# A two-layer RWKV-7 and convolution step: first stage tile by tile, and constant matmuls at waits of TensorE

### Which function is being tuned?

```python
xx = xprev - x
xr, xw, xk, xv, xa, xg = (x + xx * mix[m] for m in range(6))
r = xr @ wr
w_log = -jax.nn.softplus(-(w0 + jnp.tanh(xw @ w1) @ w2)) - 0.5
k = xk @ wk
v = xv @ wv
...
a = jax.nn.sigmoid(a0 + (xa @ a1) @ a2)
g = jax.nn.sigmoid(xg @ g1) @ g2
...
kk = heads(k * k_k)
kk = kk / jnp.maximum(jnp.sqrt(jnp.sum(kk * kk, axis=-1, keepdims=True)), 1e-12)
k = k * (1 + (a - 1) * k_a)
decay = jnp.exp(-jnp.exp(heads(w_log)))
rh, kh, vh = heads(r), heads(k), heads(v)
y, s_new = _wkv7_scan(s0, rh, decay, kh, vh, -kk, kk * heads(a))
...
out = ((y + bonus).astype(x.dtype) * g) @ wo
```

```python
x = x + _rmsnorm(m, p['norm_gain'][i, 1])
h = _rmsnorm(x, p['norm_gain'][i, 2])
f, fb = _conv_ffn(h, st_ffn[i], p['ffn_w_in'][i], p['ffn_dw_w'][i], p['ffn_dw_b'][i], p['ffn_w_out'][i])
x = x + _rmsnorm(f, p['norm_gain'][i, 3])
```

### What does the change do?

The first stage is reordered. The norm's sum is made by eight accumulating matmuls on a tile of ones that GpSimd fills (boot). Each tile is normalised, shifted and mixed for the keys before the next one; the two low-rank inputs are no longer mixed: the product with h and the product of xx with weights that ScalarE scaled (wam) are added in PSUM. Key norms are collected for four tiles in 8 rows, inverted once for four tiles, and spread over the partitions by a matmul (key_scale). Projections are cut into halves with other work between, and v0 and v1 run among the key matrices. Regions of PSUM are assigned by hand. The piece r3 has a slot in the staging area of the key matrices, and the loads on SyncE's queue are reordered. 38 small matmuls surround the norm, and 14 matmuls on constants stand at five places in later stages. TensorE:

```diff
-            pe.wait_ge(sm["con_in"], 16)
-            pe.wait_ge(sm["sq_sum"], KT - 1)
-            full(halves("norm", cc("mean", P), sq[:, 0, 0:W1], True, True))
+            def stay_warm(count):
+
+                for _ in range(count):
+                    pe.matmul(ps[:, at("k0"):at("k0") + P], boot[:, 0:P], boot[:, 0:P], start=True, stop=True)
+
+            pe.wait_ge(sm["boot_ready"], 2)
+            stay_warm(WARM[0])
+            for kt in range(KT):
+                pe.wait_ge(sm["x_sq"], kt + 1)
+                ins = halves("norm", boot[:, 0:P], sq[:, kt, 0:W1], kt == 0, kt == KT - 1)
+            full(ins)
+            stay_warm(WARM[1])
...
-            for n in range(2):
-                projection("k", n, xk, W1, 0)
-            need("l0")
...
-            for j, (src, first) in enumerate(((xw, KT), (xa, 2 * KT))):
-                for kt in range(KT):
-                    pe.wait_ge(sm["mixed"], first + kt + 1)
-                    ins = halves("lwa", wa1[:, kt, LW * j:LW * j + LW], src[:, kt, 0:W1], kt == 0, kt == KT - 1, slice(LW * j, LW * j + LW))
+            for kt in range(KT):
+                ends = kt == 0, kt == KT - 1
+                pe.wait_ge(sm["h_ready"], kt + 1)
+                halves("lwa", wa1[:, kt, :], hx[:, kt, 0:W1], kt == 0, False)
+                pe.wait_ge(sm["mixed"], kt + 1)
+                k0 = halves("k0", w0[:, kt, 0:P], xk[:, kt, 0:W1], *ends)
+                k1 = halves("k1", w0[:, kt, P:2 * P], xk[:, kt, 0:W1], *ends)
...
+                pe.wait_ge(sm["wam_ready"], 2 * kt + 2)
+                ins = halves("lwa", wam[:, kt, :], xx[:, kt, 0:W1], False, ends[1])
             full(ins)
...
-            for n in range(KT):
-                lora2(n)
-                key_sums(n)
-                if n + 2 < KT:
-                    projection("k", n + 2, xk, W1)
-                if n >= 2:
-                    key_matrix(n - 2)
...
+            pe.wait_ge(sm["con_in"], 16)
+            first_half(2)
+            key_sums(0)
+            lora2(0)
+            second_half(2)
...
+            first_half(7)
+            key_sums(6)
+            key_scale(2)
+            key_scale(3)
+            second_half(7)
+            pe.wait_ge(sm["pads_zero"], 6)
+            key_matrix(0)
+            key_matrix(1)
+            key_sums(7)
+            first_half(0, "v", xv)
+            key_matrix(2)
+            key_matrix(3)
+            for n in (4, 5, 6):
+                key_scale(n)
+            second_half(0, "v", xv)
+            key_matrix(4)
+            key_scale(7)
+            first_half(1, "v", xv)
+            key_matrix(5)
+            key_matrix(6)
+            second_half(1, "v", xv)
+            key_matrix(7)
             decode_matrix()
...
+            def keep_warm(count, at_):
+
+                for _ in range(count):
+                    pe.matmul(ps[:, at_:at_ + 512], ident, con[:, 0:512], start=True, stop=True)
+
...
+            keep_warm(4, turn_bank(1))
             turn_x(0)
             ffn(0)
+            keep_warm(2, turn_bank(1))
             turn_x(1)
...
+            pe.wait_ge(sm["gcm_ready"], 2)
+            keep_warm(3, turn_bank(1))
             pe.wait_ge(sm["conv_part"], 1)
...
             ins.then_inc(sm["var_ready"], 1)
+            keep_warm(2, 3072)
             for i in range(4):
...
                 down(f"c{i}", i, 2 * i, 2, cvo, KT)
+            keep_warm(3, turn_bank(0))
             turn_x(2)
             ffn(1)
```

SyncE's queue:

```diff
-            for i in range(INDEX["v2"], INDEX["r2"]):
-                weights(i)
+            weights(INDEX["r1"])
+
+            eng.wait_ge(sm["prod_out"], 16 * KT)
+            weights(INDEX["r3"])
+            weights(INDEX["r2"])
+            weights(INDEX["l2"])
...
-            weights(INDEX["r2"])
             eng.wait_ge(sm["tri_zero"], 1)
+            load(Wt, a["head_rows"][:, 0], sm["head_rows_in"])
+            load(bias_row, a["head_rows"][:, 1], sm["head_rows_in"])
             inverses(0)
             inverses(1)
-            weights(INDEX["r3"])
-            weights(INDEX["l2"])
             inverses(2)
             inverses(3)
...
-            for i in range(PHASE1, FIRST_LATE):
-                weights(i)
-
+
+            eng.wait_ge(sm["chunk_full"], CT_OF[f"CX{U_GROUPS - 1}"] + 1)
+            weights(PHASE1)
             eng.wait_ge(sm["s_done"], 1)
             store(out["s_wkv"], S[0][:])
-            for i in range(IN_SCAN):
-
-                eng.wait_ge(sm["chunk_full"], CT_OF[f"S{i + 2}"] + 1)
-                weights(FIRST_LATE + i)
+            for i in range(1, RING1 + IN_SCAN):
+
+                eng.wait_ge(sm["chunk_full"], CT_OF[f"S{i - 1}"] + 1)
+                weights(PHASE1 + i)
```

More of the change, by code:

```diff
@@ L75 @@
 POOL_TILE = KT - 1
-POOL_XX = 3
+WARM = (16, 22)
+KEY_GROUPS = 2
+PER_KEY = KT // KEY_GROUPS
 ROW_PARTS = 2
@@ L167, in constants @@
     put("mean", np.full((P, P), 1.0 / D))
-    put("head", i[:, None] // HS == i[None, :] // HS)
+    put("sel", i[:, None] // HS + 2 * PER_KEY - 2 == np.arange(4 * PER_KEY - 2))
     put("upto", s[:, None] <= t)
@@ L232, in slot @@
                 return base[:, s * PW:(s + 1) * PW]
+            if s == STAGED:
+                return early[:, EARLY["mats"]:EARLY["mats"] + PW]
             o = SMALL2["late"] + (s - RING1) * PW
@@ L378, in build @@
         inv_in = [sem(f"inv_in{i}") for i in range(U_GROUPS)]
-        w_in = [sem(f"w_in{i}") for i in range(RING2)]
+        w_in = [sem(f"w_in{i}") for i in range(RING2 + 1)]
         xt_in = [sem(f"xt_in{i}") for i in range(4)]
@@ L470, in _ @@
                 load(xT[:, 2 * j:2 * j + 2, 0:W1], a["xT"][:, 2 * j:2 * j + 2], xt_in[j])
+            load(par[:], a["par"], sm["par_in"])
+            for i in range(RING1 - 1):
+                weights(i)
             load(con[:], a["con"], sm["con_in"])
-            load(par[:], a["par"], sm["par_in"])
-            for i in range(RING1):
-                weights(i)
+            weights(RING1 - 1)
             load(S[0][:], a["state"], sm["state_in"])
             load(fhist[:], a["fhist"], sm["hist_in"])
-            for i in range(RING1, INDEX["v2"]):
+            for i in range(RING1, INDEX["v1"]):
                 weights(i)
-            eng.wait_ge(sm["newest_ready"], 1)
+            for name, tile in (("v1", "A1"), ("v2", "A3"), ("v3", "A4"), ("r0", "v2")):
+                eng.wait_ge(sm["full"], TI_OF[tile] + 1)
+                weights(INDEX[name])
+            eng.wait_ge(sm["newest_ready"], 2)
             store(out["shift"], newest[:])
-            for i in range(INDEX["v2"], INDEX["r2"]):
-                weights(i)
+            weights(INDEX["r1"])
[3 more added lines that the diff above has]
+            weights(INDEX["l2"])
             eng.wait_ge(sm["inv_vec"], 1)
@@ L559, in need, with projection @@
                 pe.wait_ge(w_in[SLOT[i]], 16 * (USE[i] + 1))
-            pe.wait_ge(sm["con_in"], 16)
-            pe.wait_ge(sm["sq_sum"], KT - 1)
-            full(halves("norm", cc("mean", P), sq[:, 0, 0:W1], True, True))
-            def projection(kind, n, src, cols, mixed=None):
+            def stay_warm(count):
[8 more added lines that the diff above has]
+            stay_warm(WARM[1])
+            def projection(kind, n, src, cols, kts=range(KT)):
                 name = f"{kind}{n}"
                 w = piece(f"{kind}{n // 2}", KT, 2 * P)
-                need(f"{kind}{n // 2}")
-                begin(name)
-                for kt in range(KT):
-                    if mixed is not None:
-                        pe.wait_ge(sm["mixed"], mixed + kt + 1)
+                if kts[0] == 0:
+                    need(f"{kind}{n // 2}")
+                    begin(name)
+                for kt in kts:
                     lhs = w[:, kt, P * (n % 2):P * (n % 2) + P]
@@ L579, in projection, with first_half, second_half @@
                         ins = halves(name, lhs, src[:, kt, 0:W1], kt == 0, kt == KT - 1)
-                full(ins)
+                if kts[-1] == KT - 1:
+                    full(ins)
+            def first_half(n, kind="k", src=xk):
+                projection(kind, n, src, W1, range(KT // 2))
+            def second_half(n, kind="k", src=xk):
+                projection(kind, n, src, W1, range(KT // 2, KT))
             def lora2(n):
@@ L603, in _ @@
             wa2 = l0[:, KT * P:KT * P + D]
-            begin("lwa")
-            for j, (src, first) in enumerate(((xw, KT), (xa, 2 * KT))):
-                for kt in range(KT):
-                    pe.wait_ge(sm["mixed"], first + kt + 1)
-                    ins = halves("lwa", wa1[:, kt, LW * j:LW * j + LW], src[:, kt, 0:W1], kt == 0, kt == KT - 1, slice(LW * j, LW * j + LW))
+            need("k0")
+            need("l0")
+            w0 = piece("k0", KT, 2 * P)
+            begin("k0")
+            begin("k1")
+            begin("lwa")
+            for kt in range(KT):
[5 more added lines that the diff above has]
```

(151 more changed lines are left out.)

182 lines of the change are left out of this document (89 added, 93 removed).

### What does the profiler show before the change?

One profiled execution on the slowest core, in us unless ns is written; L12 is line 12 of the kernel. 1 busy time (PEld: TensorE's weight loads), 2 busy tenths in 40 slices (PEclk: granted clock), 3 DMA queues, 4 the chain that ended last, 5 costly groups with the idle time before them and its releaser, 6 DMA issues.

```text
span 726.0 us, 13982 instructions; the slowest of 8 cores (716.7 to 726.0 us)
## 1 busy us (share of the span) xinstructions
PE 621.7 (86%) x5932; PEld 459.5 (63%) x5932; DVE 429.2 (59%) x706; ACT 354.7 (49%) x683; POOL 45.5 (6%) x86
## 2 busy tenths in 40 slices
PE   1097999768999869999996999995989686999994
PEld 0074877557889769998964566662559634566661
DVE  2895588884990013444563576766449533577754
ACT  3003486762111225855023676755889153676653
POOL 0200000000000001010400000000028100000000
PEclk9998999959999857999998999998899777999998
DMA  8401022224128770031059599999680026599910
GB/s 250 171 0 59 1 66 67 74 74 132 59 69 172 184 247 3 18 120 61 4 169 346 187 332 328 339 344 342 229 337 1 14 93 255 177 331 334 365 68 30
DMA packets 40154, 117.04 MB, mean 161 GB/s; under 512 B 24479, under 2 KB 24607, under 8 KB 27429
## 3 DMA queue, kind: packets, MB, share of 16 engines
q1 hardware_dynamic: 29728, 113.49, 46.4%
q10 hardware_dynamic: 10365, 2.66, 1.7%
HBM read 112.19 MB, written 4.05 MB: 160 GB/s over the span
## 4 chain that ended last, share of the span: by engine, by line
PE 70%; DVE 15%; ACT 7%; issue 3%; DMA 2%; SPq 2%; ACTq 0%; DVEq 0%
PE ps L553 18%; PE ps L846 12%; PE ps L614 9%; PE ps L878 6%; PE ps L880 6%; PE ps L879 6%; DVE sb_arena L1689 4%; PE ps L865 4%; PE ps L711 2%; PE ps L758 2%; SPq L458 2%; DMA sb_arena<-xT 1%; DVE sb_arena L1643 1%; DMA sb_base<-w 1%; DVE sb_arena L1385 1%
## 5 line engine op out<-in xcount | busy, mean ns | idle before, releaser
L553 PE MATMUL ps<-sb_arena,sb_base 128*128 128x261 f32 (+2 forms) x640 | 142.3, 399 | 24.7 <-DVE sb_arena L1355 18.2
L553 PEld LDWEIGHTS ps<-sb_arena,sb_base 128*128 128x128 f32 (+2 forms) x640 | 114.0, 191 | 50.3 <-issue 28.0
L878 PE MATMUL ps<-sb_w_hi,sb_hT_hi 128*106 128x512 f32 x176 | 79.4, 451 | 4.6 <-ACT sb_hT_hi L1199 4.6
L880 PE MATMUL ps<-sb_w_hi,sb_hT_lo 128*106 128x512 f32 x176 | 71.9, 409 | 0.0
L879 PE MATMUL ps<-sb_w_lo,sb_hT_hi 128*106 128x512 f32 x176 | 71.7, 407 | 0.0
L1643 DVE SCALAR_TENSOR_TENSOR sb_arena<-sb_arena,sb_par 128x106 f32<-128x106 f32 x176 | 44.2, 324 | 21.5 <-ACT sb_arena L1221 21.3
L1570 DVE TENSOR_TENSOR sb_w_lo<-sb_arena,sb_w_hi 128x2048 fp32r<-128x2048 f32 x15 | 34.4, 2293 | 33.5 <-ACT sb_w_hi L1190 33.4
L1190 ACT ACTIVATE sb_w_hi<-sb_arena 128x2048 fp32r<-128x2048 f32 x24 | 45.6, 1908 | 17.1 <-PE ps L880 12.1
L846 PE MATMUL ps<-sb_arena 128*106 128x512 f32 x112 | 50.5, 594 | 2.4 <-DVE sb_arena L1651 2.4
L846 PE MATMUL ps<-sb_base,sb_arena 128*106 128x512 f32 x96 | 46.0, 630 | 4.3 <-ACT sb_arena L1303 3.2
L878 PEld LDWEIGHTS ps<-sb_w_hi,sb_hT_hi 128*106 128x106 f32 x176 | 31.3, 178 | 20.0 <-issue 7.4
(11 more groups left out here) (204 smaller groups left out, 993.3 us busy)
## 6 DMA issues: line engine op xcount, KB each, us to landing
sb_base<-w SPq DMA_DIRECT2D x52, 1024.0 KB, 11.9
sb_arena<-w SPq DMA_DIRECT2D x45, 1024.0 KB, 11.8
sb_arena<-rows SPq DMA_DIRECT2D x1, 2688.0 KB, 18.0
sb_arena<-xT SPq DMA_DIRECT2D x4, 522.0 KB, 8.8
inverse<-sb_arena SPq DMA_DIRECT2D x4, 384.0 KB, 6.0
products<-sb_early ACTq DMA_DIRECT2D x8, 128.0 KB, 2.2
sb_arena<-products ACTq DMA_DIRECT2D x2, 512.0 KB, 4.7
sb_arena<-inverse SPq DMA_DIRECT2D x16, 64.0 KB, 4.7
```

What stands on the lines that cost most here:

```text
L553: ins = pe.matmul(ps[m, o:o + HALF], lhs, rhs[:, HALF * z:HALF * z + HALF], start=start, stop=stop)
L878: pe.matmul(up_bank(u), hT_hi[:, x, :], hi[:, k, :], start=x == 0, stop=False)
L880: ins = pe.matmul(up_bank(u), hT_lo[:, x, :], hi[:, k, :], start=False, stop=x == KT - 1)
```

### What were the times without the change?

| what | value |
|---|---|
| time, median of 2 runs | 750.47 us (740.3 and 760.64) |
| profiled execution, its time | 727.83 us |
| span of its slowest core (core 1) | 726.0 us |
| spans of the 8 cores | 716.7 to 726.0 us |
| mean granted clock of core 1 | 0.923 |
| busy: TensorE, VectorE, ScalarE | 86%, 59%, 49% |
| TensorE busy from 30 to 172 us | about 117 us |
| TensorE waits for all tiles mixed (L553) | 18.2 us, once |
| TensorE waits for key matrices' inputs (L627) | 11.5 us, 4 times |
| seven adds of squares on VectorE (L1335) | 0.71 us each, from 12.37 us on |
| one reciprocal over 522 columns | 3.42 us |
| stores of the inverses issued | 216.40 us |

### What did the forecast say?

It took late projections and waits, then the inversion with SyncE's stores and loads, to bound the way to the scan. 727.8 - 19 - 6 = 703 us profiled, set higher at 712 us for longer timed executions; range 694 to 738.

### Faster or slower?

New time over old: 0.9566, so faster.

| | before | after |
|---|---|---|
| time, median | 756.57 us (10 runs, 724.64 to 775.52) | 709.59 us (11 runs, 693.86 to 713.12) |
| profiled execution, its time | 727.83 us | 693.86 us |
| span of its slowest core | 726.0 us | 692.1 us |
| TensorE busy in that span | 621.7 us | 648.3 us |
| scan starts (first matmul of its state chain) | 275.38 us | 247.26 us |

The ratio of the change to the kernel before is 0.9566, with a 95% interval of 0.9514 to 0.9618. The ratio leaves out executions in which some cores ran at a lower granted clock than usual; the medians include them, so they differ by more (47 us) than the profiled executions do (34 us).

A forecast was written before the change was run, and what follows sets the result against it.

The forecast's parts named there:

- the 9 us that were put on top for longer executions: Whole kernel: timed executions before ran longer (740.3, 760.64 us) than the profiled one, so 703 us was raised to 712 us.
- the 19 us forecast for the way to the scan: Before the scan: its start gains 19 us, about what the key matrices gain.
- The early start: First stage: projections start near 20 us instead of 35.92 us, once the first tile is mixed.
- TensorE's 30 us: First projections: 64 matmuls (30.46 us) run on TensorE while VectorE makes the other tiles.
- The key matrices 18 us earlier: Stretch of the key matrices: the last one ends 18 us earlier, near 150 us.
- 117 + 13 + 7 = 137 us of work: TensorE to the key matrices' end: 117 us stays, plus 13 for two value projections and 7 for scale matmuls.
- the lower clock: TensorE between 36 and 172 us: less time goes to the lower granted clock; no size given.
- The scan gains about what the key matrices gain: Behind the key matrices: inversion, then SyncE's stores and loads set the scan's start, so it gains 19 us.
- VectorE drops eight reciprocals for two: VectorE ahead of the key matrices: two reciprocals replace eight of 3.42 us.
- The constant matmuls, 6 us: Later stages: constants costing 12 us inside waits win back 6 of some 10 us lost to low clock.
- The way to lose: TensorE's new order stalls on ScalarE and VectorE, constants overrun waits at half clock; ends at 755 us; slower 0.06.

### Why was the prediction right in its direction and range, and where its sum went wrong?

**The main cause.** The change wins 28.1 of its 33.9 us before the scan, because TensorE hardly waits there any more. Between 20 us and the scan its idle time falls from 43.4 to 8.1 us, while its work grows only from 212.0 to 219.2 us. Three parts of the change had to come together for it: work of TensorE that starts at the first mixed tile and fills the old waits, fewer reciprocals on VectorE ahead of the key matrices, and the last weight pieces loaded ahead of the inverses. Each part taken back alone costs most of the gain: with all tiles mixed before the first projection the span rises from 692.1 to 714.1 us; with the weight loads back among the inverses to 711.1 us; with six reciprocals given back to VectorE to 711.6 us. The three losses (22.0, 19.0 and 19.5 us) sum to more than twice the 28.1 us, so they are not shares of it. The load order put alone into the kernel before gave a ratio of 1.004; the other two were not tried alone, and neither were the 38 small matmuls around the norm. The other 5.8 us come from the constant matmuls; without them the ratio is 0.9649 instead of 0.9566.

**The total: range right, sum too small, and luck in both.** The prediction forecast 712 us and 703 us for a profiled execution. The median is 709.59 us, inside its range of 694 to 738 us, and the profiled execution took 693.86 us. So 25 us of gain were forecast for it and 34.0 us came. That 712 lies so near the median is the 9 us that were put on top for longer executions, not the sum: 693.86 us lies just outside the range. And the 19 us forecast for the way to the scan joined two errors of opposite sign, 13 us too much up to the key matrices and 23 us left out behind them.

**The early start: right in kind, 3 us too early.** The prediction took seven adds of 0.71 us and a table load of 1.28 us off the norm's chain and put the first projection near 20 us; it came at 23.16 us. Only four of the adds stood behind the last piece of x, which lands at 11.7 us; the other three had run before it:

```profile
8.72 2.34 DVE L1335 TENSOR_TENSOR sb_arena<-sb_arena 128x522 f32<-128x522 f32 x3 [8.72 <-ACT sb_arena L977]
12.37 3.13 DVE L1335 TENSOR_TENSOR sb_arena<-sb_arena 128x522 f32<-128x522 f32 x4 [1.31 <-ACT sb_arena L977]
```

And the matmuls that took their place have 3.81 us on the chain where 2.09 us were before. So the reciprocal starts at 17.17 us instead of 19.91 us and ends at 20.59 us, and the 2.5 us of the first tile follow. The claim that TensorE's 30 us then run while VectorE makes the other tiles holds: no wait over 0.5 us for a tile is left. That this start is paid in full at the scan was shown by delaying it: 15.9 us later at the start, 22.4 us later at the scan. Some 3.8 of the 22.4 us come from matmuls at half pace behind the wait. The kernel before had them too (10 matmul instructions in its first 4.08 us, where the kernel after has 24 in 5 us), so the early start won a little more than its 12.8 us.

**The key matrices 18 us earlier: the step that failed.** The prediction let them end near 150 us; the stretch ended at 167.68 us instead of 172.48 us, 4.8 us earlier. Its own terms do not give 150 us: a start at 20 us and 117 + 13 + 7 = 137 us of work end at 157 us, with no wait at all, and for the rest it counted on the lower clock without a number. Measured were a start at 23.16 us, 137.8 us of work and 6.7 us of waits. So the work came out as its terms had it, and nothing is left in it that the clock gave back. Of the waits 4.48 us are one: the first key matrix waits for its PSUM region, which a product on VectorE frees only behind five pairs of scalings. Behind that wait the granted clock is 0.50 from 125 to 135 us, and it falls again to 0.76 and 0.55 from 140 to 150 us. The window rows:

```profile
120.00:125.00 5.00, 0.54 (x41) 0.57 (x45) 4.47 (x11) 3.98 (x11) 0.00 (x0) 0.72 0.00 0
125.00:130.00 5.00, 5.00 (x170) 4.81 (x159) 4.76 (x9) 0.60 (x1) 0.00 (x0) 0.50 0.18 31
130.00:135.00 5.00, 4.70 (x16) 2.63 (x13) 2.21 (x5) 2.48 (x3) 0.00 (x0) 0.50 0.53 133
135.00:140.00 5.00, 5.00 (x163) 4.17 (x166) 2.17 (x1) 0.38 (x1) 0.00 (x0) 0.92 0.37 108
140.00:145.00 5.00, 4.76 (x72) 3.86 (x60) 2.10 (x4) 0.82 (x2) 0.00 (x0) 0.76 0.62 149
145.00:150.00 5.00, 5.00 (x13) 3.47 (x13) 4.03 (x7) 0.00 (x0) 0.00 (x0) 0.55 0.39 116
```

The Trainium skill says in "TensorE: Matmul & The Clock Gate", section "What's actually happening", that an idle array falls to half clock, and lists 1.2 GHz for it. The rows from 120 to 135 us agree. The fall after 140 us has no such wait before it: it comes behind a run of small matmuls of the key matrices (163 instructions from 135 to 140 us) with TensorE listed as busy.

**"The scan gains about what the key matrices gain": wrong.** The scan gained 28.1 us and the key matrices 4.8 us. The prediction took the inversion for the link that sets the scan, and gave nothing for the work and the waits that leave the stretch behind the key matrices. TensorE was busy there for 94.3 of 102.9 us before, and for 79.0 of 79.6 us now: its own queue was the path. Of the 23.3 us won there, 14.1 us are the two value projections that are already done (56.71 us of values before, 42.60 us now), 5.1 us the waits for the inverses, 2.8 us the wait for the last weight piece, and 1.7 us the matmuls right behind that wait (5.45 us before, 3.74 us now); 0.4 us is lost elsewhere. With the loads back among the inverses the piece landed at 240.6 us, TensorE waited 17.3 us for it and the piece before it, and the scan started 20.5 us later. The inverses' last load moved by 16 us with an inversion that ended only 4.9 us earlier, since no weight piece stands between them; with the loads back it went out at 247.68 us again.

**"VectorE drops eight reciprocals for two": right, and it matters.** Six given back, 20.5 us of VectorE, moved the scan by 18.8 us. The Trainium skill says in "VectorE: DVE Perf Modes", section "First, the fixed hardware budget", that a reciprocal is an iterative divide with a repeat count of 8. The rows agree that it is dear: 3.42 us against 0.70 us for a product of the same 522 columns. It stays dear for 8 partitions: 3.40 us.

**The constant matmuls, 6 us: right in size.** 5.8 us fewer from the scan's start to the end in the profiles, 6 us by the ratios. That the clock is kept up through the waits held at the first place (ahead of the first turn of x) and at the fourth (behind the means), where it was 1.00. At the fifth, ahead of the third turn, it was 1.00 up to 575 us and 0.66 in the next 5 us. It did not hold at the second, where two matmuls stand and the clock was 0.50 from 475 to 480 us, nor at the third, ahead of the means: 0.50 from 545 to 550 us.

**The way to lose did not come.** It let the new order stall on ScalarE and VectorE and the constants run over. TensorE's waits fell instead, and the constants made no turn of x late: TensorE still waited for the norm at each of the three, 6.2 us in all, where 14.0 us were before.

### What carries over to other kernels?

Where two paths meet at one stage, undoing one part and adding one part give different answers: three parts here cost 19 to 22 us each when taken out, and the one that was put alone into the old kernel gave nothing. Check a forecast end against its own terms: start, work and waits must add up to it, and a term without a number is not a gain. Read, for each path, when it arrives, and price a change by the later of the two. A load whose slot comes free late holds everything behind it in its queue: ask what stands behind a load before moving it forward.

### What did the runs show of the hardware that was not expected?

- A load that waits for its slot held four stores of finished inverses for 13.6 us (inversion done at 213.9 us, stores at 227.53 us, v7 done at 227.13 us), and for 15.6 us with the values behind the key matrices (199.44 to 215.01 us).
- A late start costs more than itself: 15.9 us at the first projection became 22.4 us at the scan. The granted clock was 0.50 from 25 to 45 us, in and behind an 18.8 us wait, where the kernel after, which waits for one tile only, had 1.00 from 20 to 40 us.
- The granted clock that the windows list can be wrong early in a run: behind the 18.2 us wait of the kernel before they list 1.00 from 35 to 40 us, but the matmul instructions took 0.41 us each there and 0.20 us each from 45 us on. The length of matmuls of one size shows the clock where the listed value is in doubt.
- The reciprocal took 3.42 us on 128 partitions and 3.40 us on 8, so collecting the norms of four tiles into 8 rows leaves one reciprocal in place of four.
